# Hybrid attention block with expert retrieval: the normalisation of the attention probabilities on ScalarE in place of VectorE

### Which function is being tuned?

```python
h_lat = rms_norm(x_lat, g_pre_mix) * (1.0 + sc1) + sh1
h_ctx = rms_norm(x_ctx, g_pre_mix) * (1.0 + csc1) + csh1
# token mixer: 512 channels of convolution and 8 heads of neighbourhood attention
s = concat([q k_window * scale + bias, q k_ctx * scale])
p = softmax(s)                       # one row: 576 latent and 256 context keys
att = p @ v
y = concat([conv, att]) @ w_out
x_lat = x_lat + gt1 * rms_norm(y, g_post_mix)
# channel mixer: product-key retrieval, 8 heads x 16 experts of 16384 for each token
h = rms_norm(x_lat, g_pre_ffn) * (1.0 + sc2) + sh2
f = sum over picked experts of gate * gelu(h . u[idx]) * v[idx]
x_lat = x_lat + gt2 * rms_norm(f, g_post_ffn)
```

### What was edited?

ScalarE gets a second instruction for each head, behind the exponential: a copy of the 128x832 scores with the reciprocal of their sum as its scale. It waits on a new semaphore, which VectorE's reciprocal raises. VectorE's multiplication is left out.

```diff
--- before.py
+++ after.py
@@ -340,6 +340,7 @@
         biased = sem("biased")
         neg_done = sem("neg_done")
         exp_done = sem("exp_done")
+        rsum_done = sem("rsum_done")
         prob_done = sem("prob_done")
         prob_turned = sem("prob_turned")
         pT_act = sem("pT_act")
@@ -897,6 +898,11 @@
                 nc.scalar.activation(score[u % SCORES], score[u % SCORES], ACT.Exp, bias=neg_max[:, u:u + 1],
                                      accum_out=sums[:, u:u + 1]).then_inc(exp_done, 1)
 
+            def normalise(u):
+                act.wait_ge(rsum_done, u + 1)
+                nc.scalar.activation(score[u % SCORES], score[u % SCORES], ACT.Copy,
+                                     scale=rsum[:, u:u + 1]).then_inc(prob_done, 1)
+
             def copy_probs(u):
                 act.wait_ge(prob_turned, u + 1)
                 if u >= 2:
@@ -911,15 +917,19 @@
 
             probs(0)
             probs(1)
+            normalise(0)
+            normalise(1)
             read_piece(spread + 1)
             read_piece(spread + 2)
             for g in range(1, PAIRS + 1):
                 copy_probs(2 * g - 2)
                 if g < PAIRS:
                     probs(2 * g)
+                    normalise(2 * g)
                 copy_probs(2 * g - 1)
                 if g < PAIRS:
                     probs(2 * g + 1)
+                    normalise(2 * g + 1)
                 if g >= 2:
                     copy_out(g - 2)
             copy_out(PAIRS - 1)
@@ -1158,9 +1168,7 @@
 
             def normalise(u):
                 v.wait_ge(exp_done, u + 1)
-                c.then_wait(v, nc.vector.reciprocal(rsum[:, u:u + 1], sums[:, u:u + 1]))
-                nc.vector.tensor_scalar(score[u % SCORES], score[u % SCORES], rsum[:, u:u + 1], None,
-                                        ALU.mult).then_inc(prob_done, 1)
+                nc.vector.reciprocal(rsum[:, u:u + 1], sums[:, u:u + 1]).then_inc(rsum_done, 1)
 
             def copy_probs(u):
                 v.wait_ge(prob_turned, u + 1)
```

### What did one profiled run look like?

How to read it: one execution, slowest core, us unless ns; L and a number is a source line. 1 busy time by engine, 2 the same in 40 slices (tenths; PEclk the granted TensorE clock), 3 DMA queues, 4 the chain that set the end, 5 groups by cost and what they waited for, 6 DMA issues and landing times.

```text
span 636.4 us, 5902 instructions; the slowest of 8 cores (630.1 to 636.4 us)
## 1 busy us (share of the span) xinstructions
PE 469.4 (74%) x1844; PEld 233.1 (37%) x1844; DVE 373.4 (59%) x991; ACT 168.7 (27%) x397; POOL 125.4 (20%) x139
## 2 busy tenths in 40 slices
PE   2468899997997567686777688588767756767655
PEld 0038655654554543242333334234322222222222
DVE  0059899986887865555545655555555553444342
ACT  1168442225413211311311311221221131111112
POOL 2000000000000332323323232323232232222200
PEclk9997999999999978889889898979898898898987
DMA  8994978496969899999999999999999999999980
GB/s 235 340 309 118 313 265 267 145 299 229 343 213 316 289 315 336 339 341 342 326 331 342 342 338 344 330 332 339 341 346 343 328 334 324 334 346 340 342 306 34
DMA packets 30433, 192.46 MB, mean 302 GB/s; under 512 B 3329, under 2 KB 3585, under 8 KB 9793
## 3 DMA queue, kind: packets, MB, share of 16 engines
q0 software_dynamic: 18432, 134.23, 62.2%
q1 hardware_dynamic: 11970, 57.86, 27.8%
HBM read 191.55 MB, written 0.52 MB: 302 GB/s over the span
## 4 chain that ended last, share of the span: by engine, by line
DMA 57%; DVE 17%; PE 15%; issue 6%; ACT 2%; SPq 2%; POOL 0%; DVEq 0%
DMA ada_reg<-in_peer_uv,idx 24%; DMA wide_reg<-in_peer_uv,idx 19%; PE ps L776 9%; DMA macc<-in_peer_uv,idx 7%; DMA wide_reg<-in_w_in_t 5%; DVE conv_reg L1124 5%; DVE macc L1110 4%; PE ps L576 2%; DMA ada_reg<-in_w_ada 2%; DVE wide_reg L1051 2%; DVE wide_reg L1073 1%; PE ps L663 1%; SPq L468 1%; SPq L476 1%; DVE slab_reg L1051 1%
## 5 line engine op out<-in xcount | busy, mean ns | idle before, releaser
L1424 DVE CUSTOM_DVE_ANT_0 wide_reg<-wide_reg,ps 128x1024 f32<-128x1024 f32 x63 | 76.9, 1221 | 95.6 <-DMA wide_reg<-in_peer_uv,idx 95.6
L1027 POOL DMA_INDIRECT ada_reg<-in_peer_uv,idx x52 | 49.0, 943 | 323.1 <-DVE idx L1364 211.5
L1424 DVE CUSTOM_DVE_ANT_0 wide_reg<-ada_reg,ps 128x1024 f32<-128x1024 f32 x52 | 63.5, 1221 | 74.4 <-DMA ada_reg<-in_peer_uv,idx 74.4
L776 PE MATMUL ps<-wide_reg 128*128 128x512 f32 x132 | 66.3, 645 | 27.4 <-ACT wide_reg L972 27.4
L776 PE MATMUL ps<-ada_reg,conv_reg 128*128 128x512 f32 x112 | 64.0, 727 | 27.8 <-ACT conv_reg L972 27.8
L1027 POOL DMA_INDIRECT wide_reg<-in_peer_uv,idx x63 | 59.3, 942 | 113.2 <-PE ps L776 111.9
L776 PE MATMUL ps<-wide_reg,conv_reg 128*128 128x512 f32 x120 | 61.5, 658 | 17.8 <-ACT conv_reg L972 17.8
L776 PE MATMUL ps<-ada_reg,wide_reg 128*128 128x512 f32 x96 | 49.4, 662 | 21.1 <-ACT wide_reg L972 21.1
L576 PE MATMUL ps<-wide_reg 128*128 128x158 bf16 (+2 forms) x480 | 56.8, 281 | 5.8 <-DVE wide_reg L1073 4.2
L776 PEld LDWEIGHTS ps<-wide_reg 128*128 128x128 f32 x132 | 26.7, 210 | 67.8 <-ACT wide_reg L972 37.3
L978 ACT ACTIVATE conv_reg<-conv_reg 128x2 f32<-128x2 f32 x64 | 13.0, 203 | 143.5 <-DVE conv_reg L1424 143.5
(11 more groups left out here) (186 smaller groups left out, 547.1 us busy)
## 6 DMA issues: line engine op xcount, KB each, us to landing
ada_reg<-in_w_ada SPq DMA_DIRECT2D x20, 1024.0 KB, 8.8
wide_reg<-in_w_in_t SPq DMA_DIRECT2D x20, 512.0 KB, 6.8
wide_reg<-in_w_out SPq DMA_DIRECT2D x4, 1024.0 KB, 14.3
qkv_reg<-in_wq_t SPq DMA_DIRECT2D x4, 1024.0 KB, 26.4
slab_reg<-in_xs SPq DMA_DIRECT2D x6, 512.0 KB, 22.4
qkv_reg<-in_w_ada SPq DMA_DIRECT2D x3, 1024.0 KB, 22.0
slab_reg<-in_wq_t SPq DMA_DIRECT2D x3, 1024.0 KB, 16.9
slab_reg<-in_bias SPq DMA_DIRECT2D x5, 288.0 KB, 8.2
```

What stands on the lines that cost most here:

```text
L776: last = nc.tensor.matmul(bank(F_BANKS + h), diag[n % DIAGS], uv_buf[n % PAIR_BUFS][:, D + h * HALF:D + (h + 1) * HALF], start=(n == 0), s ...
L1027: pool.indirect_dma_start(uv_buf[n % PAIR_BUFS], None, io["peer_uv"], bass.IndirectOffsetOnAxis(ap=idx[:, n:n + 1], axis=0)).then_inc(uv_i ...
L1424: nc.vector.tensor_tensor_reduce(prod, uv_buf[n % PAIR_BUFS][:, 0:D], banks(Y_BANKS), 1.0, 0.0, ALU.mult, ALU.add, dots[:, n:n + 1]).then_ ...
```

### What were the times without the change?

| quantity | before |
|---|---|
| median of 3 runs | 638.99 us (638.96 to 640.0) |
| profiled execution, its own time | 638.19 us |
| span of its slowest core | 636.4 us (cores: 630.1 to 636.4) |
| busy: PE / DVE / ACT / POOL | 469.4 / 373.4 / 168.7 / 125.4 us |
| data moved | 192.46 MB, 302 GB/s over the span |
| chain that ended last: DMA / DVE / PE | 57% / 17% / 15% |

### What did the forecast say?

The prediction took the engines' hand-over ring in the attention, delayed by ScalarE's order, to decide the time: 639.0 + 2.35 us for late outputs = 641.35 us, nothing regained. It predicted 641.3 us, between 640.0 and 643.0.

### Did it help?

Change in run time: +0.25%.

The kernel takes 640.68 us after the change and 639.15 us before it (medians of 20 runs of each). The ratio is 1.0025, with a 95% interval of 1.0014 to 1.0036: slower by 0.9 to 2.3 us. The profiled execution took 640.36 us, and the span of its slowest core is 638.6 us.

What follows compares the result with a forecast made beforehand.

Steps and rivals of the forecast that it cites:

- The cost of one head: ScalarE's queue in the attention: 0.95 us for the scaled copy plus 0.4 us standstill, some 1.35 us more per head.
- The slack of the first pairs: Start of the attention: pair 0 has slack, its turns waiting for the last value projection; pair 1 loses 0.2 us.
- The delay of the outputs: Output copies behind two more normalisations on ScalarE: next outputs 2.0 us later in pair 2, 2.35 us in pair 3.
- VectorE's saved work: VectorE in the attention: its eight saved multiplications, 5.2 us, fall into its waits.
- Nothing is regained: Gathers behind the attention: they start later by the same 2.35 us and run at the DMA's pace.
- The way to the other side: Idle DMA before the gathers loads weights sooner, giving back 2.35 us: 638.9 us; chances 0.05 faster, 0.13 within 0.2%.

### Why was the prediction right, and one of its terms too large?

- **The main cause.** The change makes the kernel about 1.6 us slower (medians 639.15 and 640.68 us, ratio 1.0025, interval 1.0014 to 1.0036) because ScalarE works through its instructions in their fixed order. Its two new normalisations for each pair of heads stand ahead of the copy that takes an earlier pair's outputs out of PSUM, and TensorE waits for that copy: 1.44 us in front of the outputs of pair 1 and 0.90 us in front of those of pair 2 (the pairs are numbered 0 to 3), where it did not wait before. Counted from the first exponential, the sums that close VectorE's chain start at 39.3 us, 37.3 before. With that one copy moved ahead of the second normalisation the distance was 38.1 us, and the time was between 0.04% below and 0.26% above the kernel before. The other 0.8 us are the smaller part: in both orders TensorE came to the outputs of pair 1 0.4 us late before any wait for the copy, which fits the longer way of each head, and with the copy moved it still waited 0.23 us there. No run isolates this part.

- **The cost of one head, right in mechanism and a little too large.** The prediction took 0.95 us for the copy with scale and 0.4 us of standstill between the exponential and it, in which the sum is read, VectorE takes the reciprocal and the signals pass. The instruction took 0.98 to 0.99 us, but it overlaps the following one by 0.09. From the end of the exponential to its start it was 0.47 us for the first head of pair 2 and 0.32 us for the second, and for the first ScalarE had stood idle 0.20 us before the change as well. The output copy behind both therefore came 2.4 us later than before in place of 2.7 (19.94 us after the first exponential, 17.50 before).

- **The slack of the first pairs, right.** It forecast nothing for pair 0 and 0.2 us for pair 1. The turns of pair 0 came on time, and the first outputs, which TensorE makes behind a turn of pair 1, came 0.17 us later. With only heads 0 to 3 normalised on ScalarE the attention was 0.2 us longer and the kernel took 637.09 us against 637.35 (ratio 0.9996, 0.9985 to 1.0008).

- **The delay of the outputs, the term that was mis-sized.** It forecast 2.0 us for the outputs of pair 1 and 2.35 us for those of pair 2, and put the latter into the sum. Counted from the first exponential they came 1.85 and 1.99 us later, and the attention ended 2.00 us later. For the 2.35 it moved the second output copy by 3.3 us (173.78 to 177.05) and gave no working for it; the copy moved by 2.8 us. The second wait for the copy adds only a little to the first: TensorE arrives late already and idles 0.90 us in place of 1.44.

- **VectorE's saved work, right.** It forecast that the 5.2 us would fall into waits. VectorE was idle 7.7 us in front of its reciprocals after the change and 2.5 us before. With the multiplication left out on both engines the attention was only 0.7 us shorter and the time the same (ratio 0.9979 to 1.0015). From 148 to 188 us in the kernel before TensorE was busy 37.12 of the 40 us and VectorE 30.25, with waits of up to 3.9 us. The Trainium skill (Perfetto Trace Analysis, section Optimizing Scalar/DVE Operations) says that it may make sense to move work to ScalarE where VectorE is saturated. By these numbers that condition wasn't met here.

- **"Nothing is regained", too strong where TensorE's clock is concerned.** With 7 us of extra VectorE work ahead of the last modulation sum the kernel took 641.88 us against 637.35, a ratio of 1.0040 to 1.0093: about 4.3 us, not 7. Between the last sum and the first gather 1.5 us came back, as TensorE's clock had recovered from its low level before the first query projection began. For the change the stretch from the closing sums to the first gather was 0.5 us shorter than before in one pair of profiles and 0.2 in another. The query projection alone was shorter by as much (means of the eight cores 5.07 and 4.62 us, and 5.35 and 5.14). That fits 2.0 us in the attention and 1.6 in the time, but the difference is inside the interval of the timing, and the projection differs by more than that between cores of one run. So it isn't shown that the change is what gives it back.

- **The way to the other side** (weights in place sooner, gathers that give the whole delay back) did not happen. On a second chip the mean of the cores had the first gather 1.8 us later and the end 1.65 us later. From the first gather to the end of the core it is 416.7 us before and after in the one pair of profiles and 420.1 and 420.0 us in the other, so the gathers gave nothing back.

### What carries over to other kernels?

Before an operation is moved to an engine with more idle time, write down what stands behind its new place in that engine's order and who waits for it. ScalarE was busy 27% of the whole time and 16.68 of the 40 us of the attention, and still one copy of 0.25 us behind the moved work held TensorE up. Where a moved operation needs an answer from the engine that it left, put short independent work into the standstill: with the copy put there, the moved operation started only 0.02 us later and TensorE's waits shrank from 1.44 and 0.90 us to 0.23 and 0.17. And price the relief first: the same kernel without the operation at all shows the most that moving it can bring, here 0.7 us in the attention.

### What did the runs show of the hardware?

- The copy with a per-partition scale on 128x832 f32 takes 0.98 to 0.99 us on ScalarE, the exponential 0.97 to 0.99, VectorE's multiplication by a per-partition scalar 0.65. With the change, on the slowest core, ScalarE stood idle 0.23 us between the read of its sum and the start of the scaled copy when VectorE was free, and up to 0.44 us when VectorE still had work ahead of the reciprocal.
- TensorE's granted clock fell to 0.50 near 200 us, behind or in stretches in which TensorE waited, and the cost depends on what falls into the low stretch. The first query projection of 32 matmuls took 5.37 us with the low stretch on it and 4.07 us clear of it; the eight matmuls ahead of it took 1.97 and 1.32 us. In the profiled run of the kernel before, seven of the eight cores had the low stretch there and one had not, with waits of the same length in front. The cores differ by up to 2.1 us between the closing sums and the first gather (30.4 to 32.6 us), 1.7 of them in the query projection. What decides whether a core has the low stretch isn't shown.
- Inside the attention nothing varied: the distance from the first turn to the closing sums was equal to 0.03 us on all eight cores of each kernel, while whole runs of one kernel spread over several us. For changes of this size such a distance separates theories that the timing can't.
